# Attention jobs of a decoder's last stage: the product of a job with V moves one place up, weight rounding one step later, a key copy one step later

### What does this kernel compute?

```python
def _odd_layer(x, pos, mk, mv, attend, norm_g, w_in, qn, kn, w_out, mem_qn):
    xn = _rms(x, norm_g)
    q, k, v, g_c, qi, wi, ki, xq, g_x = _split(xn @ w_in, ODD_SPLITS)
    q = _rope(_rms(heads(q, AT_HEADS), qn), pos)
    k = _rope(_rms(heads(k, AT_KV_HEADS), kn), pos)
    ...
    yC = attend(q, k, v, qi, wi, ki).reshape(B, T, AT_W) * jax.nn.silu(g_c)
    yX = _mem_attn(...).reshape(B, T, XA_W) * jax.nn.silu(g_x)
    y = jnp.concatenate([yC, yX], axis=-1) @ w_out
    return x + y, (k, v, ki)
```

### Which lines change?

Six edits, all in the odd layer:

- TensorE: in a slot `mix(g - 4)` now comes ahead of `transposes(g - 3)` and `scores(g)`.
- VectorE: `y_of(g - 4)` now comes ahead of `masked(g)`.
- `tot` has four places and not five (which the new order on VectorE allows), elsewhere in the same buffer.
- ScalarE's weight pieces begin in slot 46 and not 45.
- SyncE's stores of the samples' result are written two slots later, with two yields fewer behind them.
- ScalarE's copy of the turned keys in the front is one step later.

```diff
@@ layer1_front, ScalarE, head_squares
                         scaled(c.q_rows[u], c.qk_ssq[u], hs).then_inc(hsc, 1)
                         yield
+                yield
                 act.wait_ge(ktu, 1)
                 A(c.kT[:, :, :].rearrange("p h t -> p (h t)"), c.banks[:, :], ACT.Copy).then_inc(c.kT_made, 1)
@@ layer1_back, buffers
-        mx, neg, rec = ([...] for at, w, r in (
-            (6256, 2, 3), (6262, 1, 3), (6269, 1, 2)))
+        mx, neg, tot, rec = ([...] for at, w, r in (
+            (6256, 2, 3), (6262, 1, 3), (6265, 1, 4), (6269, 1, 2)))
-        tot = [F[:, 6284 + u:6285 + u] for u in range(5)]
@@ SyncE, weights
+                yield
+                yield
                 sp.wait_ge(sy, 4)
...
-                for _ in range(19):
+                for _ in range(17):
                     yield
@@ TensorE, jobs
                 for g in range(JOBS + 4):
+                    if g >= 4:
+                        mix(g - 4)
                     if 3 <= g < JOBS + 3:
                         transposes(g - 3)
                     if g < JOBS:
                         scores(g)
-                    if g >= 4:
-                        mix(g - 4)
                     yield
@@ ScalarE, weights
                 yield
+                yield
                 act.wait_ge(sst, 16 * 2 * 4)
...
                     yield
-                yield
@@ VectorE, jobs
                 for g in range(JOBS + 4):
+                    if g >= 4:
+                        y_of(g - 4)
                     if g < JOBS:
                         masked(g)
-                    if g >= 4:
-                        y_of(g - 4)
                     yield
```

More of the change, by code:

```diff
@@ L3826, in layer1_back @@
         qT = [t.rearrange("p (h q) -> p h q", q=P) for t in qT]
-        mx, neg, rec = ([F[:, at + w * u:at + w * u + w] for u in range(r)] for at, w, r in (
-            (6256, 2, 3), (6262, 1, 3), (6269, 1, 2)))
+        mx, neg, tot, rec = ([F[:, at + w * u:at + w * u + w] for u in range(r)] for at, w, r in (
+            (6256, 2, 3), (6262, 1, 3), (6265, 1, 4), (6269, 1, 2)))
         minus = F[:, 6271:6272]
-        tot = [F[:, 6284 + u:6285 + u] for u in range(5)]
         gam, tmp = c.qk_gam, c.qk_tmp
@@ L4439, in exps @@
                 y = sm[g % 3][:, 0:width(g)]
-                A(y, y, ACT.Exp, bias=neg[g % 3][:, :], scale=SC, accum_out=tot[g % 5][:, :]).then_inc(ex, 1)
+                A(y, y, ACT.Exp, bias=neg[g % 3][:, :], scale=SC, accum_out=tot[g % 4][:, :]).then_inc(ex, 1)
             def jobs():
@@ L4578, in y_of @@
                 dve.wait_ge(ex, g + 1)
-                V.reciprocal(rec[g % 2][:, :], tot[g % 5][:, :]).then_inc(rc, 1)
+                V.reciprocal(rec[g % 2][:, :], tot[g % 4][:, :]).then_inc(rc, 1)
                 dve.wait_ge(rc, g + 1)
```

### Where does the old version spend its time?

The page is one execution under the profiler, slowest core; times in us unless marked ns, Lnnn a source line. Parts: engine busy times, 40 slices in busy tenths (PEclk is TensorE's granted clock), DMA queues, the critical chain, the costliest instruction groups (busy, mean ns, idle before and its releaser), DMA issues. The chain is left out here.

```text
span 1791.0 us, 25876 instructions
## 1 busy us (share of the span) xinstructions
PE 1709.5 (95%) x9077; PEld 1316.5 (74%) x9077; DVE 935.9 (52%) x2214; ACT 604.0 (34%) x1280; POOL 425.9 (24%) x665
## 2 busy tenths in 40 slices
PE   6999999999999999999999999999999599999999
PEld 5666788777788887887776566788767367777887
DVE  6412653323586665221541467888879575574111
ACT  3110332111122113110311346878856355574000
POOL 4301222100143352000362001121004665420000
PEclk9999999999999999999999999999999799999999
DMA  6433443455556468221323112333533585443231
GB/s 220 134 100 114 129 117 108 157 164 159 172 180 192 137 205 307 106 96 42 119 83 107 57 59 73 96 119 121 177 133 115 177 254 161 131 156 112 83 124 48
DMA packets 145196, 239.18 MB, mean 134 GB/s; under 512 B 21222, under 2 KB 75398, under 8 KB 145066
## 3 DMA queue, kind: packets, MB, share of 16 engines
q1 hardware_dynamic: 120650, 172.75, 29.9%
q0 software_dynamic: 18352, 57.29, 10.1%
q10 hardware_dynamic: 6064, 7.47, 1.2%
HBM read 171.21 MB, written 66.17 MB: 133 GB/s over the span
## 5 line engine op out<-in xcount | busy, mean ns | idle before, releaser
L1285 PE MATMUL ring_acc<-ring_w_hi,layer_xT_hi 128*128 128x512 f32 x640 | 261.0, 408 | 0.2 <-PE all_banks L1428 0.2
L1287 PE MATMUL ring_acc<-ring_w_hi,layer_xT_lo 128*128 128x512 f32 x640 | 249.9, 390 | 0.0
L1286 PE MATMUL ring_acc<-ring_w_lo,layer_xT_hi 128*128 128x512 f32 x640 | 249.6, 390 | 0.0
L2855 PE MATMUL front_acc<-front_w_hi,front_xT_hi 128*128 128x512 f32 x520 | 217.2, 418 | 9.5 <-DVE front_w_lo L3404 5.6
L2856 PE MATMUL front_acc<-front_w_lo,front_xT_hi 128*128 128x512 f32 x520 | 203.9, 392 | 0.0
L2857 PE MATMUL front_acc<-front_w_hi,front_xT_lo 128*128 128x512 f32 x520 | 203.8, 392 | 0.0
L1285 PEld LDWEIGHTS ring_acc<-ring_w_hi,layer_xT_hi 128*128 128x128 f32 x640 | 120.3, 188 | 31.9 <-issue 9.0
L1287 PEld LDWEIGHTS ring_acc<-ring_w_hi,layer_xT_lo 128*128 128x128 f32 x640 | 120.1, 188 | 26.2
L1286 PEld LDWEIGHTS ring_acc<-ring_w_lo,layer_xT_hi 128*128 128x128 f32 x640 | 120.4, 188 | 25.3 <-issue 2.6
L3169 ACT ACTIVATE front_index_rows<-odd_bias,front_candidate,front_minus_sign 128x1024 bf16<-128x1024 f32 (+1 forms) x124 | 133.0, 1078 | 10.5 <-DVE front_candidate L3490 10.4
L2855 PEld LDWEIGHTS front_acc<-front_w_hi,front_xT_hi 128*128 128x128 f32 x520 | 97.6, 188 | 49.9 <-issue 18.8
(11 more groups left out here) (712 smaller groups left out, 3487.8 us busy)
## 6 DMA issues: line engine op xcount, KB each, us to landing
all_w<-in_w_even POOLq DMA_DIRECT2D x80, 256.0 KB, 3.7
h_even<-layer_st SPq DMA_DIRECT2D x79, 256.0 KB, 2.2
all_w<-in_w_odd POOLq DMA_DIRECT2D x61, 256.0 KB, 3.7
h_odd<-front_st SPq DMA_DIRECT2D x55, 256.0 KB, 2.1
layer_scratch<-h_even SPq DMA_DIRECT2D x46, 256.0 KB, 3.1
all_scratch<-in_w_mem SPq DMA_DIRECT2D x32, 256.0 KB, 3.9
all_scratch<-h_even SPq DMA_DIRECT2D x32, 256.0 KB, 3.4
all_scratch<-x SPq DMA_DIRECT2D x14, 512.0 KB, 3.8
```

The source lines that it names most:

```text
L1285: T.matmul(out[0:rows, :], xh[:, kk, to], wh[:, r, :], start=(kk == 0), stop=False)
L1286: T.matmul(out[0:rows, :], xh[:, kk, to], wl[:, r, :], start=False, stop=False)
L1287: ins = T.matmul(out[0:rows, :], xl[:, kk, to], wh[:, r, :], start=False, stop=(kk == KC - 1))
L2855: T.matmul(out[0:rows, :], xh[:, k, to], wh[:, r, :], start=(k == 0), stop=False, skip_group_check=True)
```

### How fast was the old version?

| | |
|---|---|
| median of 3 runs | 1795.83 us |
| profiled execution | 1792.64 us, span 1791.0 us, granted clock 0.988 |
| TensorE busy | 1709.5 us, 95% of the span |
| TensorE weight load busy | 1316.5 us, 74% |
| VectorE busy | 935.9 us, 52% |
| ScalarE busy | 604.0 us, 34% |
| GpSimd busy | 425.9 us, 24% |
| back stage | from 1410.6 us to the end; its jobs until 1633 us |

### Faster or slower?

Change in run time: +2.6%.

| | before | changed |
|---|---|---|
| median of 4 runs | 1795.78 us (1792.64 to 1797.74) | 1842.38 us (1837.55 to 1844.5) |
| ratio, 95% interval | | 1.0257 [1.0231, 1.0284] |
| profiled span, granted clock | 1791.0 us, 0.988 | 1839.8 us, 0.983 |
| TensorE busy | 1709.5 us | 1720.2 us |

The change makes the kernel 46.6 us slower; forecast were 34. The sign and the range (1812 to 1844) held, the value lies near the range's upper end. The spans differ by 48.8 us, though TensorE is busy for only 10.7 us more: the rest is waiting.

A forecast was written before the change was run, and what follows sets the result against it. TensorE, busy for 95% of the span, was taken as the bound, with hand-overs just fitting behind its work. Terms 9.0 + 12.0 + 1.4 + 14.7 = 37.1 on 1792.64 gave 1829.7, stated as 1830 us, range 1812 to 1844.

The forecast's parts named there:

- the ring: Before the weights: long scores, mask, exponentials, copies, product, transposes, next scores wait in a loop, 7.33 us a pair against 5.25.
- The end of the front, 9.0: The later key copy delays TensorE's transposes L3051 and all behind them, including the barrier: 9.0 us.
- The 7.4 us and the clock: At the front's end, L3051 comes 7.4 us later, and the low clock after the gap costs 1.6 us.
- Nothing covers it: At the front's end, TensorE has no other work to hide the delay, and VectorE and ScalarE end with it.
- Jobs 6 to 29, 12.0: Twelve pairs lose 6.3, 6.3 and 1.5 us, less 2.1 for key-page waits that vanish: 12.0 us.
- the three plain pairs: Pairs 10, 14 and 18, with no other TensorE work in the gap, lose 2.1 us each: 6.3.
- the six others: Pairs with the samples' scores or turned queries lose 1.5 us in all; vanishing waits for key pages give 2.1 back.
- pairs 6, 24 and 26: They have some other TensorE work, but the queries' squares and copies stretch ScalarE's part as much: 6.3 us lost.
- The rival on the clock: In the back, some 22 pairs get gaps and the clock falls in them: 16 us more, 1846; chance 0.12.
- The weights, 14.7: From scores(46) to the end of product(63), 58.80 us become 73.5, so 14.7 us later.
- the second ring: In the weights, VectorE waits for ScalarE's piece of the same slot, holding up y_of and the next mask: 7.17 us a pair.
- At no cost: `tot` with four places, SyncE's yields and y_of first on VectorE were each taken to cost nothing.

The follow-up runs named there:

- experiment 9: The changed kernel with GpSimd's multiplications by the norm and gamma (L4110, L4116) over one element, not computing the layer: 1829.23 us, ratio 1.0193.
- experiment 1: The kernel before with only the key copy moved behind the index copy L3198: 1799.97 us, ratio 1.0022.
- experiment 2: The kernel before with the key copy made four times in a row in its old place, delaying L3051: 1795.74 us, ratio 1.0006.
- experiment 8: The changed kernel with L4576 replaced by one VectorE instruction over a 128x2 tile with its accumulator: 1831.31 us, ratio 1.0195.
- experiment 12: The changed kernel with the key copy in its old place, the weights' subtraction one slot later and one instruction over 128x2 for L4576: 1816.55 us, ratio 1.012.
- experiment 4: The kernel before with only TensorE's product first in its slot and VectorE's y_of ahead of the mask: 1829.29 us, ratio 1.0186.
- experiment 6: The changed kernel with ScalarE's weight pieces back in their old slot: 1833.89 us, ratio 1.0209.
- experiment 7: The changed kernel with VectorE's subtraction of the weights also one slot later: 1833.75 us, ratio 1.0209.
- experiment 5: The kernel before with only ScalarE's weight pieces one slot later: 1801.97 us, ratio 1.0031.

### Why was the prediction right, and where not?

**The sign, and the method.** In the jobs the kernel before had hardly any slack on TensorE, so where nothing else fills the gap, a hand-over that comes later costs its delay. The two rings were right in place and size: 7.29 us for 7.33 in the pair of jobs 14 and 15, and 7.07 for 7.17. The other two plain pairs were longer than the ring even with the collisions nearly gone: 8.5 and 7.9 us in experiment 9.

That the range held is in part luck. The 4.9 us too much for the front nearly cancel the 5.2 missed in jobs 0 to 5, and the measured value lies 1.6 us inside the upper end. The sum itself, 37.1 us on top of the median of 1795.8, gives 1833; I wrote 1830 without a reason for the difference.

**The end of the front, 9.0, measured 4.1.** The 7.4 us and the clock were right up to the last store, 9.8 us later. The step that failed is "Nothing covers it". I had looked at TensorE, VectorE and ScalarE there and not at GpSimd, whose DRAIN of 7.33 us held the barrier until 5.9 us after SyncE had come to it. The list of SyncE's waits shows the 5.9 us, though under TensorE's name. Experiments 1 and 2 show that they are cover.

**Jobs 0 to 5, nothing, measured 5.2.** I began the sum at job 6. Jobs 4 and 5 alone lose 4.4, with the first long L4576 (1433.24) and half clock from 1433 to 1444 us. Experiment 9 brings this down to 1.7, experiment 8 only to 4.0, though it has no long instruction either; what makes the difference is not settled.

**Jobs 6 to 29, 12.0, measured 18.4.** Two errors of opposite sign. The ring costs 7.4 to 8.3 us (experiments 9 and 8), and 11.4 in experiment 12 with more of the low clock. In experiment 9 the three plain pairs lose 7.2 (forecast 6.3) and the six others gain 0.7 (forecast 1.5 - 2.1), but pairs 6, 24 and 26 lose 0.9 and not 6.3: my claim that the queries' squares and copies stretch ScalarE's part by as much as they fill TensorE's was wrong, and that they lost 6.2 in the changed kernel is luck. What I lacked was the collision between L4576 and GpSimd: 6.0 us of long L4576 in these jobs, and more of the low clock: 20.8 us of it in these jobs against 11.3 in experiment 8, worth up to 4.8. Together 10.8; the difference to experiment 8 is 10.1. I had priced the mask's end from one pair and had not asked what else could stretch it.

**The rival on the clock** came in part. Its extent was wrong: four stretches where the kernel before has one, all ahead of scores(28) and none in the stretch of the weights, with 14 waits of up to 2.3 us; and two of the four follow the gaps of some 4 us that the collisions make (3.96 and 4.35). The Trainium skill's rule on frequent small idles ("TensorE: Matmul & The Clock Gate", section "A second HAM failure mode: psum-queue depth-cycling") would have the clock fall in the stretch of the weights as well. In the changed kernel it did not; in experiment 8, with much the same waits, it did once, for 3.4 us from 1602.1, beside the end of a gap of 2.25 us.

**The weights, 14.7, measured 16.85.** The value is near, its division was not: I wrote that the second ring sets the pace and gave it the whole loss. Experiments 4, 6 and 7 show 8.0 us for the product's place, without the pieces, and 8.8 for the pieces. Of the 2.1 us by which the sum was short, the seven pairs from job 46 to 60 gave back 1.2 (52.3 for 53.5), and the last four jobs with their drain took 3.4 more (23.3 for 19.9).

**At no cost.** For `tot` and SyncE no run shows a cost: experiment 12 contains both and adds up without them. For y_of the zero says too little: without it, the product's move costs 80.6 us and not 33.2. y_of first by itself was not run. I listed the copies, the exponential and the mask as the ring, and passed over the one semaphore (`yd`) that ties the product to the y_of ahead of it; had that edit been left out, the forecast would have been a further 47 us too low.

**The rest.** 2.45 us lie before any edit; the moment at which L3051's predecessor ends differs by up to 6 us between profiled executions of kernels with the same code there (1391.8 in the kernel before, 1397.7 in experiment 5), so this is scatter.

### What carries over to other kernels?

Where one engine is full, write down, for each step that moves the ring of waits through it and add its durations; do so with every semaphore in the functions moved, those of reused banks too. Look for a cover where a stage ends: the queue's own list of waits shows whether the barrier is waiting for something else, and the rows of every engine at the barrier's line show for whom; the name in the list was the wrong one here. And ask of each short instruction in a ring what it does at its slowest, beside another engine's work; here 1.4 us of rare long cases did not show in the time of a kernel that had slack for them, and 9.3 us cost 11 in one that had not.

### What did the runs show of the hardware?

- A VectorE instruction on 128x1 that reads two tiles and a scalar from SBUF took 1.43 to 2.73 us in place of 0.22 when a GpSimd tensor_tensor of 1.9 to 2.4 us ran beside it for more than its end; one with a single SBUF tile took 0.15 us beside the same, five times in experiment 8.
- At the barrier at the end of the front GpSimd's DRAIN took 7.33 us in all fourteen traces, TensorE's 1.1 to 3.3, those of the other three at most 0.51; behind it a wait of 3.8 us more ahead of L3051 was free within 0.7 us.
- A gap of 3.96 us on TensorE was followed by 6.8 us at the lower clock; gaps of 2.04 and 2.72 by 3.4 us each, but one of 2.3 us in the weights' stretch by none (in experiment 8 one of 2.25 there by 3.4).
